# Differencing the values instead of the stick lengths in a stick-breaking attention tail

## The chip, the cores and the metric

The kernel runs on all 8 NeuronCores of one Trainium2 chip, one program with different data on each core. There is no traffic between the cores; a core computes 128 of the 1024 output rows. The metric is the time of the slowest core in microseconds (us). The profile is that of one execution, on its slowest core (core 2). Engines: PE is TensorE (matmuls and transposes), DVE is VectorE, ACT is ScalarE, POOL is GpSimd, SP is the engine that here only issues DMAs, in the order of its program, each after its waits.

## The reference, cut to what matters

One layer with two branches: stick-breaking attention (8 heads of 64) and a gated DeltaNet (4 heads of 128), merged by sigmoid gates and projected. What the change touches is the attention:

```python
def stick_breaking_attention(q, k, v):
    # A[t,s] = beta_ts * prod_{s<j<t}(1 - beta_tj), strictly causal
    ...
        z = jnp.einsum('bhqd,bhkd->bhqk', qb, kb) * scale
        log_keep = jnp.where(valid, jax.nn.log_sigmoid(-z), 0.0)
        later = lax.cumsum(log_keep, axis=3, reverse=True) - log_keep
        w = jnp.where(valid, jnp.exp(jax.nn.log_sigmoid(z) + later), 0.0)
        outs.append(jnp.einsum('bhqk,bhkd->bhqd', w, vb))
```

The weight of key s is a difference of two neighbours: with L[s] the product of (1 - beta) over the keys from s on (the length of stick that is left), w[s] = L[s+1] - L[s], and L is 1 behind the last key.

## The kernel before, in words

The program has three parts on each engine: a start (norm, modulation, first projection), a middle (DeltaNet and the projections of keys and values), and an end (`sp_end`, `pe_end`, `act_end`, `dve_end`), in which the change lies. The order of work on each engine is the order in which these functions are written; engines meet only at semaphores.

In the end part the loop `for h in range(SBH)` runs over the 8 heads. A head takes: scores on PE (`scores`, two heads at a time, z in PSUM); `keep` on ACT (sigmoid of -z into `stick`, 128 queries by 1024 keys); `scan` on DVE (a running product from the last key to the first, in place, which gives L; `floor` keeps it at 1 where a key is not valid); `pieces` on DVE (the differences of neighbouring columns of `stick`, whose column 1024 holds 1, into `wdif`); `flips` on PE (8 transposes of `wdif` into banks 4 and 5); `copy_w` on ACT (2 copies out of PSUM into `wT`); and, for two heads at once, `values` on PE (`wT` against the rows of v in `vrows`).

Between these stand the "own" chunks: 1 MB blocks of weights, numbered o = 0 to 17, each loaded by SP into a ring of five places (`load_own`), rounded by ACT into a high part (`split_hi_own`), whose rest DVE makes into a low part (`split_lo_own`, 128x2048 elements, 2.28 us), and then used by PE in 24 matmuls (`own_unit`, three for each of 8 k-tiles; o = 0 to 13) or in the branch projections (o = 14 to 17). ACT takes each unit's result out of PSUM (`keep_own`), and the next units wait for that. The place of the ring for chunk 9 comes free when unit 4 is through, that for chunk 10 when unit 5 is.

The values come back from DRAM: `rowbuf` holds the projected rows, `spill` writes them to a scratch (`kv_dram`), and `sp_end` reads them into `vrows` in two halves (heads 0 to 3 and 4 to 7), 1 MB each, in the same DMA queue as the own chunks. `values` is the only reader.

The last wait of DVE's head loop is the one of head 7; behind it `branch_dn`, the last `values`, the merge and the output projection (`project_out`) follow on PE up to the end.

Of the kernel before, what the change touches and what calls it, by code (L numbers as in the profile page):

```python
# [37 lines left out]
def hybrid_block(nc, xT, xown, cols, ada1, adag, adab, rows_in, w1, wdn, wkv, wba, wown, const, real, out):  # L38
# [18 lines left out]
    with ctx:  # L57
# [46 lines left out]
        share = r("share", [P, 1])  # L104
        state = r("state", [P, DNH, P])
# [92 lines left out]
        wout = [place(f"wout{n}", at, [P, KT, CHUNK]) for n, at in enumerate((112, 120, 128, 170))]  # L198
        r = Region(128, 136.125)
        stick = [r(f"stick{i}", [P, S + 8]) for i in range(2)]  # L200
# [3 lines left out]
        wdif = [place(f"wdif{i}", 174 + 4 * i, [P, S]) for i in range(2)]  # L204
        wdifr = [place(f"wdifr{i}", 174 + 4 * i, [P, S], F32R) for i in range(2)]
# [10 lines left out]
        kv_dram = nc.dram_tensor("kv_scratch", (4, P, ST, CHUNK), F32, kind="Internal").ap()  # L216
# [79 lines left out]
        def sp_start(sp):  # L296
# [28 lines left out]
            load_kv(sp, 0)  # L325

# [216 lines left out]
        (u_mm, u_ok, kv_split_hi, kv_split_lo) = (sem("kv_" + n) for n in ("u_mm", "u_ok", "hi", "lo"))  # L543
        spilled = [sem(f"spilled{c}") for c in range(4)]
# [1015 lines left out]
        def pool_middle(pool):  # L1560
# [44 lines left out]
        (z_mm, keep_ok, one_ok, scan_ok, dif_ok, t_mm, w_ok, v_mm, floor_ok) = (sem("a_" + n) for n in (  # L1605
            "z_mm", "keep_ok", "one_ok", "scan_ok", "dif_ok", "t_mm", "w_ok", "v_mm", "floor_ok"))
# [12 lines left out]
        def load_own(sp, o):  # L1619
# [12 lines left out]
            elif o == 5:  # L1632
                sp.wait_ge(g["out"], OUT_SUM)
                sp.wait_ge(spilled[3], 16)
            elif o == 6:
                sp.wait_ge(kt_mm, 2 * PAIRS)
            elif o < F0:
                sp.wait_ge(own_mm, o - RING + 1)
            elif o < F0 + 2:
                sp.wait_ge(own_mm, B0)  # L1640
            elif o == F0 + 2:
                sp.wait_ge(dif_ok, SBH)
            else:
                sp.wait_ge(t_mm, 2 * SBH)
# [169 lines left out]
        def keep(act, h):  # L1814

            act.wait_ge(z_mm, h + 1)
            if h >= 2:
                act.wait_ge(dif_ok, h - 1)
            z = psum[:, 2 * (h % 2):2 * (h % 2) + 2, :].rearrange("p a b -> p (a b)")
            nc.scalar.activation(stick[h % 2][:, 0:S], z, ACT.Sigmoid, scale=-1.0).then_inc(keep_ok, 1)  # L1820

        def scan_floor(dve):

            dve.wait_ge(spilled[2], 16)
# [3 lines left out]
        def scan(dve, h):  # L1828

            dve.wait_ge(keep_ok, h + 1)  # L1830
            s_ = stick[h % 2][:, 0:S][:, ::-1]
            nc.vector.tensor_tensor_scan(s_, s_, floor[:][:, ::-1], 1.0, ALU.mult, ALU.max).then_inc(scan_ok, 1)  # L1832

        def pieces(dve, h):

            dve.wait_ge(scan_ok, h + 1)
            if h >= 2:
                dve.wait_ge(t_mm, 2 * (h - 1))
            nc.vector.tensor_tensor(wdif[h % 2][:], stick[h % 2][:, 1:S + 1], stick[h % 2][:, 0:S], ALU.subtract).then_inc(dif_ok, 1)

        def flips(pe, h):
            pe.wait_ge(dif_ok, h + 1)
            for half in range(2):
# [4 lines left out]
                for kb in range(4):  # L1848
                    t = turn_r(bank(4 + half)[:, P * kb:P * kb + P], wdifr[h % 2][:, 512 * half + P * kb:512 * half + P * kb + P])
                t.then_inc(t_mm, 1)  # L1850

        def copy_w(act, h):
            for half in range(2):
# [3 lines left out]
                nc.scalar.copy(wT[:, h % 2, 4 * half:4 * half + 4].rearrange("p k q -> p (k q)"), bank(4 + half)).then_inc(w_ok, 1)  # L1857
# [153 lines left out]

        def sp_end(sp):
# [17 lines left out]
            sp.wait_ge(spilled[3], 16)  # L2030
            sp.dma_start(vrows[:, 1], kv_dram[3]).then_inc(v_in[1], 16)
# [56 lines left out]
        def act_end(act):  # L2088
# [4 lines left out]
            act.wait_ge(one_ok, 2)  # L2093
# [39 lines left out]
        def dve_end(dve):  # L2133
            low_queries(dve, 0)

            for i in range(2):
                nc.vector.memset(stick[i][:, S:S + 1], 1.0).then_inc(one_ok, 1)
# [7 lines left out]
            pieces(dve, 0)  # L2145
# [134 lines left out]
```

## Time and profile before

| | |
|---|---|
| median of 3 runs | 441.4 us (439.12 to 445.3) |
| the profiled execution | 438.65 us |
| its span on core 2, first to last instruction | 436.9 us |
| PE, DVE, ACT busy over the span | 402.1, 283.4, 183.5 us |
| 333.5 to 402.0 us (68.5 us): PE, DVE, ACT busy | 55.74, 64.74, 49.02 us |
| the same stretch: share of the 16 DMA engines | 0.79 |
| 404.0 to 437.0 us (33 us): PE, DVE busy | 28.51, 9.66 us |

The profiled execution lies 1.75 us above its span. "Busy" is the time in which an engine works on an instruction; an engine can be busy and late, or idle without harm. Over the whole span PE is the busiest; in the head loop DVE is. The rows further down come from the views of the same execution: the windows (busy time of each engine in a stretch), the chain of waits (followed back from the last instruction), the timeline of one engine, the groups by line, and the waits.

### The profile page before, as it was taken

The page shows a single profiled execution, that of the slowest core. Times are in us where ns is not written, and L with a number is a line of the kernel's source. Part 1 is how long each engine was busy: PE and PEld are TensorE (multiplying, and loading weights), DVE is VectorE, ACT ScalarE, POOL GpSimd, SP SyncE. Part 2 cuts the span into 40 slices and gives each one's busy share as a digit, 9 for nine tenths or more (in the row PEclk, how much of TensorE's full clock was granted, in tenths as well). Part 3 has the DMA queues.
Part 4 walks back from the last instruction along what each step waited for, and adds up shares of the span by engine and source line. Part 5 has one row for each costly group of instructions (what it writes and reads, how often), then busy time and mean ns, then how long its engine had stood idle before and what let it go on. Part 6 is the DMA issues. An engine that isn't in the chain of part 4 may idle for free.

```text
span 436.9 us, 7890 instructions; the slowest of 8 cores (435.0 to 436.9 us)
## 1 busy us (share of the span) xinstructions
PE 402.1 (92%) x3318; PEld 360.5 (83%) x3318; DVE 283.4 (65%) x438; ACT 183.5 (42%) x350; POOL 74.3 (17%) x33
## 2 busy tenths in 40 slices
PE   5979999999999999899979999999979779995987
PEld 5956777899788988788879989999978678985975
DVE  1558534492629889999973723433588997999332
ACT  2474334453683543214312321413138865767010
POOL 0000000302656232204010710212153000000000
PEclk9999999999999999999999999999998888998999
DMA  7999730040211135674036325053285996758401
GB/s 178 344 292 315 254 100 2 1 146 0 98 49 50 61 133 186 188 243 156 2 98 157 49 98 194 2 163 127 98 287 196 296 289 235 255 201 278 182 0 48
DMA packets 26694, 66.06 MB, mean 151 GB/s; under 512 B 15650, under 2 KB 17698, under 8 KB 20516
## 3 DMA queue, kind: packets, MB, share of 16 engines
q1 hardware_dynamic: 26660, 65.57, 46.9%
q8 instruction: 26, 0.43, 0.4%
q14 instruction: 8, 0.07, 0.1%
HBM read 57.70 MB, written 7.87 MB: 150 GB/s over the span
## 4 chain that ended last, share of the span: by engine, by line
PE 58%; DVE 25%; issue 6%; ACT 5%; DMA 4%; SPq 1%; POOL 0%; DVEq 0%; ACTq 0%
PE psum L239 13%; PE psum L241 12%; PE psum L240 12%; DMA xt<-xT 4%; DVE blocks L1063 3%; PE psum L1994 3%; PE psum L247 3%; DVE cacc L744 3%; DVE stick L1832 3%; DVE outer L1061 2%; DVE own_lo L1664 2%; PE psum L1175 2%; PE psum L1197 2%; ACT own_hi L1656 1%; PE psum L340 1%
## 5 line engine op out<-in xcount | busy, mean ns | idle before, releaser
L239 PE MATMUL psum<-kv_hi,hhi 128*128 128x256 f32 (+1 forms) x256 | 77.3, 302 | 0.0
L240 PE MATMUL psum<-kv_lo,hhi 128*128 128x256 f32 (+1 forms) x256 | 72.8, 285 | 0.0
L241 PE MATMUL psum<-kv_hi,hlo 128*128 128x256 f32 (+1 forms) x256 | 72.8, 284 | 0.0
L239 PEld LDWEIGHTS psum<-kv_hi,hhi 128*128 128x128 f32 x256 | 49.0, 191 | 3.0 <-issue 2.5
L240 PEld LDWEIGHTS psum<-kv_lo,hhi 128*128 128x128 f32 x256 | 49.3, 192 | 0.0
L241 PEld LDWEIGHTS psum<-kv_hi,hlo 128*128 128x128 f32 x256 | 49.1, 192 | 0.0
L239 PE MATMUL psum<-own_hi,hhi 128*128 128x256 f32 x112 | 34.9, 312 | 4.4 <-issue 3.2
L744 DVE SCALAR_TENSOR_TENSOR cacc<-dnT,par,cacc 128x1023 f32<-128x1023 f32 (+2 forms) x24 | 36.5, 1519 | 0.8
L239 PE MATMUL psum<-hhi,w3hi 128*128 128x512 f32 (+1 forms) x96 | 35.1, 366 | 1.4 <-issue 1.4
L241 PE MATMUL psum<-hhi,w3lo 128*128 128x512 f32 (+1 forms) x96 | 34.0, 355 | 0.0
L240 PE MATMUL psum<-hlo,w3hi 128*128 128x512 f32 (+1 forms) x96 | 34.0, 355 | 0.0
L1664 DVE TENSOR_TENSOR own_lo<-own_raw,own_hi 128x2048 fp32r<-128x2048 f32 x14 | 31.7, 2284 | 3.0 <-ACT own_hi L1656 3.0
L240 PE MATMUL psum<-own_lo,hhi 128*128 128x256 f32 x112 | 33.0, 295 | 0.0
L241 PE MATMUL psum<-own_hi,hlo 128*128 128x256 f32 x112 | 32.9, 294 | 0.0
L588 POOL TENSOR_TENSOR kv_lo<-kv_raw,kv_hi 128x2048 fp32r<-128x2048 f32 (+1 forms) x3 | 14.1, 4694 | 94.0 <-ACT kv_hi L583 94.0
L1656 ACT CAST own_hi<-own_raw 128x2048 fp32r<-128x2048 f32 x15 | 28.7, 1915 | 2.3 <-DMA own_raw<-wown 2.3
L1664 POOL TENSOR_TENSOR own_lo<-own_raw,own_hi 128x2048 fp32r<-128x2048 f32 x4 | 18.3, 4573 | 59.9 <-ACT own_hi L1656 45.7
L239 PEld LDWEIGHTS psum<-own_hi,hhi 128*128 128x128 f32 x112 | 22.9, 205 | 6.5 <-issue 6.5
L691 POOL TENSOR_TENSOR w3lo<-w3raw,w3hi 128x1024 fp32r<-128x1024 f32 x8 | 19.9, 2488 | 48.9 <-ACT w3hi L687 48.9
L239 PE MATMUL psum<-hhi,w1hi 128*128 128x512 f32 x64 | 26.4, 413 | 1.5 <-DVE hlo L477 1.5
L329 PE MATMUL psum<-ident 128*128 128x128 f32 x172 | 21.3, 291 | 4.7 <-DMA ones<-const 4.7
L241 PE MATMUL psum<-hhi,w1lo 128*128 128x512 f32 x64 | 25.1, 392 | 0.0
(265 smaller groups left out, 899.1 us busy)
## 6 DMA issues: line engine op xcount, KB each, us to landing
own_raw<-wown SPq DMA_DIRECT2D x18, 1024.0 KB, 6.7
ada<-ada SPq DMA_DIRECT2D x8, 1024.0 KB, 11.6
xt<-xT SPq DMA_DIRECT2D x4, 1024.0 KB, 12.0
kv_raw<-wkv SPq DMA_DIRECT2D x4, 1024.0 KB, 6.3
w3raw<-wdn SPq DMA_DIRECT2D x8, 512.0 KB, 5.2
kv_scratch<-rowbuf SPq DMA_DIRECT2D x4, 1024.0 KB, 8.1
adagb<-adag SPq DMA_DIRECT2D x8, 512.0 KB, 4.6
wout<-wown SPq DMA_DIRECT2D x4, 1024.0 KB, 7.8
```

The costliest lines, as they stand in the source:

```text
L239: nc.tensor.matmul(out_, lh, rh, start=first, stop=False, skip_group_check=True)
L240: nc.tensor.matmul(out_, lh, rl, start=False, stop=False, skip_group_check=True)
L241: return nc.tensor.matmul(out_, ll, rh, start=False, stop=last, skip_group_check=True)
L247: return nc.tensor.transpose(out_.bitcast(F32R), in_, identr[:, :])
L329: nc.tensor.transpose(bank(0)[:, 0:P], ident[:, :], ident[:, :])
L588: subtract(kv_lo[c][:], kv_raw[c][:], cast(kv_hi[c][:]), ALU.subtract).then_inc(kv_split_lo, 1)
L691: nc.gpsimd.tensor_tensor(w3lo[i % 3][:], w3raw[i % 3][:], cast(w3hi[i % 3][:]), ALU.subtract).then_inc(w3_lo, 1)
L744: f = nc.vector.scalar_tensor_tensor(out=acc[:, j:], in0=raw[:, 0:S - j], scalar=tap(DNH + t, TAPS - 1 - j), in1=acc[:, j:], op0=ALU.mult, ...
L1063: ch(nc.vector.tensor_tensor(blocks[:, 0, 0:k, k + 1:32], blocks[:, 0, 0:k, k + 1:32], new, ALU.add))
L1656: copy(own_hi[slot(o)][:], own_raw[slot(o)][:]).then_inc(own_hi_ok[o % 2], 1)
L1664: subtract(own_lo[slot(o)][:], own_raw[slot(o)][:], cast(own_hi[slot(o)][:]), ALU.subtract).then_inc(own_lo_ok[o % 2], 1)
L1832: nc.vector.tensor_tensor_scan(s_, s_, floor[:][:, ::-1], 1.0, ALU.mult, ALU.max).then_inc(scan_ok, 1)
```

## The change

The sum over keys of (L[s+1] - L[s]) v[s] is written in another way, by moving the difference to the values: with v[-1] = 0 it is the sum over s of (L[s] - 1) (v[s-1] - v[s]). So the stick lengths themselves are transposed, ACT subtracts 1 where it copies them out of PSUM, and the values are differenced once for all heads.

- `pieces` goes (8 instructions on DVE), and with it `wdif`, the column of ones and the extra wait; `flips` reads `stick` and waits for the scan.
- `copy_w` is an activation with a bias column (`minus_one`, -1) instead of a copy.
- `value_steps` is new on DVE, once for each half of the values, at h = 0 and h = 3: it subtracts `vrows` from `vprev`, 128x2048 elements, in place.
- `vprev` is the values one row up. Since rows are on partitions, it is read from DRAM by a second DMA of 1 MB per half: the scratch for v has one more row, `spill` writes the last partition once more into row 0, one block on, and SP writes zeros for its first block early in the program.
- `vprev` has one buffer, so the loads of the second half wait until the first `value_steps` is through (`load_values`).
- Two of the output weights change places, and their loads wait for other semaphores.

```diff
-        kv_dram = nc.dram_tensor("kv_scratch", (4, P, ST, CHUNK), F32, kind="Internal").ap()
+        kv_dram = nc.dram_tensor("kv_scratch", (2, P, ST, CHUNK), F32, kind="Internal").ap()
+        v_dram = nc.dram_tensor("v_scratch", (2, P + 1, ST, CHUNK), F32, kind="Internal").ap()
...
             load_kv(sp, 0)
+            sp.wait_ge(state_ok, 1)
+            for c in range(2):
+                sp.dma_start(v_dram[c, 0:1, 0:1], state[0:1, 0:2, :].rearrange("p h d -> p (h d)")).then_inc(spilled[2 + c], 16)
...
-            sp.dma_start(kv_dram[c], rowbuf[:, BUF[c]]).then_inc(spilled[c], 16)
+            if IS_V[c]:
+                sp.dma_start(v_dram[c - 2, 1:P + 1], rowbuf[:, BUF[c]]).then_inc(spilled[c], 16)
+                sp.dma_start(v_dram[c - 2, 0:1, 1:ST], rowbuf[P - 1:P, BUF[c], 0:ST - 1]).then_inc(spilled[c], 16)
+            else:
+                sp.dma_start(kv_dram[c], rowbuf[:, BUF[c]]).then_inc(spilled[c], 16)
...
-        def pieces(dve, h):
-            dve.wait_ge(scan_ok, h + 1)
-            if h >= 2:
-                dve.wait_ge(t_mm, 2 * (h - 1))
-            nc.vector.tensor_tensor(wdif[h % 2][:], stick[h % 2][:, 1:S + 1], stick[h % 2][:, 0:S], ALU.subtract).then_inc(dif_ok, 1)
+        def value_steps(dve, c):
+            dve.wait_ge(v_in[c], 16 * 2)
+            nc.vector.tensor_tensor(vrows[:, c], vprev[:], vrows[:, c], ALU.subtract).then_inc(dv_ok, 1)
...
-            pe.wait_ge(dif_ok, h + 1)
+            pe.wait_ge(scan_ok, h + 1)
...
-                nc.scalar.copy(wT[:, h % 2, 4 * half:4 * half + 4].rearrange("p k q -> p (k q)"), bank(4 + half)).then_inc(w_ok, 1)
+                nc.scalar.activation(wT[:, h % 2, 4 * half:4 * half + 4].rearrange("p k q -> p (k q)"), bank(4 + half), ACT.Identity,
+                                     bias=minus_one[:, 0:1]).then_inc(w_ok, 1)
...
-            pe.wait_ge(v_in[c], 16)
+            pe.wait_ge(dv_ok, c + 1)
...
+        def load_values(sp, c):
+            sp.wait_ge(spilled[2 + c], VS)
+            if c:
+                sp.wait_ge(dv_ok, 1)
+            else:
+                sp.wait_ge(red_ok, 4)
+                sp.wait_ge(kn_ok, 4)
+            sp.dma_start(vrows[:, c], v_dram[c, 1:P + 1]).then_inc(v_in[c], 16)
+            sp.dma_start(vprev[:], v_dram[c, 0:P]).then_inc(v_in[c], 16)
...
-            sp.wait_ge(spilled[2], 16)
-            sp.dma_start(vrows[:, 0], kv_dram[2]).then_inc(v_in[0], 16)
+            load_values(sp, 0)
             for o in range(7, 9):
                 load_own(sp, o)
-            sp.wait_ge(spilled[3], 16)
-            sp.dma_start(vrows[:, 1], kv_dram[3]).then_inc(v_in[1], 16)
+            load_values(sp, 1)
...
                 if h + 1 < SBH:
                     scan(dve, h + 1)
-                    pieces(dve, h + 1)
+                if h in (0, 3):
+                    value_steps(dve, h // 3)
```

On DVE, at head 0 of the loop, this stood before (`stick_196` and `wdif_199` are head 1's; the last two rows are the low parts of chunks 5 and 6; in brackets the semaphores that a row waits for):

```order
L1664 TENSOR_TENSOR own_lo_187<-own_raw_181,own_hi_175 128x2048 [waits own_lo0,own_hi0]
L1832 SCALAR_TENSOR_TENSOR stick_196<-stick_196,floor 128x1024 [waits a_keep_ok]
L1839 TENSOR_TENSOR wdif_199<-stick_196 128x1024 [waits a_scan_ok]
L1724 TENSOR_TENSOR outer<-qrow 128x256 [waits own_ok]
L1725 TENSOR_REDUCE ssa<-outer 128x4 [waits dve_chain]
L1248 TENSOR_TENSOR sso<-sso,ntq 128x4 [waits g_out]
L1664 TENSOR_TENSOR own_lo_188<-own_raw_182,own_hi_176 128x2048 [waits own_lo1,own_hi1]
L1664 TENSOR_TENSOR own_lo_189<-own_raw_183,own_hi_177 128x2048 [waits own_lo0,own_hi0]
```

And this stands there now:

```order
L1676 TENSOR_TENSOR own_lo_188<-own_raw_182,own_hi_176 128x2048 [waits own_lo0,own_hi0]
L1844 SCALAR_TENSOR_TENSOR stick_197<-stick_197,floor 128x1024 [waits a_keep_ok]
L1849 TENSOR_TENSOR vrows<-vprev,vrows 128x2048 [waits v_in0]
L1736 TENSOR_TENSOR outer<-qrow 128x256 [waits own_ok]
L1737 TENSOR_REDUCE ssa<-outer 128x4 [waits dve_chain]
L1259 TENSOR_TENSOR sso<-sso,ntq 128x4 [waits g_out]
L1676 TENSOR_TENSOR own_lo_189<-own_raw_183,own_hi_177 128x2048 [waits own_lo1,own_hi1]
L1676 TENSOR_TENSOR own_lo_190<-own_raw_184,own_hi_178 128x2048 [waits own_lo0,own_hi0]
```

Where the difference of head 1 stood, an instruction now stands that waits for two DMAs (`v_in0`), ahead of the low parts of chunks 5 and 6.

On SP's queue this stood before, from chunk 6 to chunk 10 (chunk 6 is the first row, chunks 7 and 8 the third and fourth, chunks 9 and 10 the last two):

```order
L1648 DMA own_raw_183<-wown 128x2048 [waits a_kt_mm]
L2027 DMA vrows<-kv_scratch 128x2048 [waits spilled2,own_mm]
L1648 DMA own_raw_179<-wown 128x2048 [waits own_mm]
L1648 DMA own_raw_180<-wown 128x2048 [waits own_mm]
L2031 DMA vrows<-kv_scratch 128x2048 [waits spilled3]
L2033 DMA gate<-g_scratch 128x1024 [waits gate_out]
L1648 DMA own_raw_181<-wown 128x2048 [waits own_mm]
L1648 DMA own_raw_182<-wown 128x2048 [waits own_mm]
```

And this stands there now:

```order
L1660 DMA own_raw_184<-wown 128x2048 [waits a_kt_mm]
L2030 DMA vrows<-v_scratch 128x2048 [waits kn_red_ok,kn_kn_ok,spilled2,own_mm]
L2031 DMA vprev<-v_scratch 128x2048
L1660 DMA own_raw_180<-wown 128x2048 [waits own_mm]
L1660 DMA own_raw_181<-wown 128x2048 [waits own_mm]
L2030 DMA vrows<-v_scratch 128x2048 [waits a_dv_ok,spilled3]
L2031 DMA vprev<-v_scratch 128x2048
L2052 DMA gate<-g_scratch 128x1024 [waits gate_out]
L1660 DMA own_raw_182<-wown 128x2048 [waits own_mm]
L1660 DMA own_raw_183<-wown 128x2048 [waits own_mm]
```

Two transfers of 1 MB are added, one of them ahead of chunks 7 and 8, and the second half of the values waits for DVE (`a_dv_ok`) with the gate and chunks 9 and later behind it.

## Rows read from the trace of the kernel before

**Rows 1.** Windows: us; busy PE, PEld, DVE, ACT, POOL; PEclk, DMA share, GB/s.

```profile
335.00:365.00 30.00, 23.33 (x173) 21.71 (x172) 29.45 (x34) 21.22 (x36) 0.00 (x0) 0.83 0.94 297
380.00:385.00 5.00, 5.00 (x50) 4.62 (x48) 4.97 (x3) 2.53 (x5) 0.00 (x0) 1.00 0.65 220
```

**Rows 2.** Chain of waits in order of time: start us, us, what.

```profile
346.94 0.47 PE psum L239
...
353.92 1.09 ACT wT L1857 x2
...
356.81 0.94 ACT stick L1820
...
358.34 3.61 PE psum L1874 x32
361.95 0.51 PE psum L239
...
367.40 1.81 ACT own_hi L1656
369.23 0.96 DVE own_lo L1664
```

**Rows 3.** Timeline of DVE at three places: start us, us, what.

```profile
336.90 1.22 DVE L1839 TENSOR_TENSOR wdif<-stick 128x1024 f32<-128x1024 f32 x1
338.04 2.28 DVE L1664 TENSOR_TENSOR own_lo<-own_raw,own_hi 128x2048 fp32r<-128x2048 f32 x1
340.24 2.28 DVE L1832 TENSOR_TENSOR_SCAN stick<-stick,floor 128x1024 f32<-128x1024 f32 x1
342.56 1.23 DVE L1839 TENSOR_TENSOR wdif<-stick 128x1024 f32<-128x1024 f32 x1
343.70 0.42 DVE L1724 TENSOR_TENSOR outer<-qrow 128x256 f32<-128x256 f32 x1
...
373.76 1.23 DVE L1839 TENSOR_TENSOR wdif<-stick 128x1024 f32<-128x1024 f32 x1
...
377.56 4.48 DVE L1664 TENSOR_TENSOR own_lo<-own_raw,own_hi 128x2048 fp32r<-128x2048 f32 x2
...
400.35 1.23 DVE L1839 TENSOR_TENSOR wdif<-stick 128x1024 f32<-128x1024 f32 x1
```

**Rows 4.** One line's instructions: count, ns min/median/max, first and last start.

```profile
L1839 DVE TENSOR_TENSOR wdif<-stick x8: 1215/1226/1228, 336.9 to 400.4; 128x1024 f32<-128x1024 f32 x8
```

**Rows 5.** DMA issues by line, each with its landing: values 0, chunk 7, values 1.

```profile
L2027 SPq DMA_DIRECT2D vrows<-kv_scratch x1: 378/378/378, 333.6 to 333.6; - x1
DMA to landing us min/median/max: 10.0/10.0/10.0
...
L1648 SPq DMA_DIRECT2D own_raw<-wown x1: 328/328/328, 334.6 to 334.6; - x1
DMA to landing us min/median/max: 11.9/11.9/11.9
...
L2031 SPq DMA_DIRECT2D vrows<-kv_scratch x1: 710/710/710, 337.9 to 337.9; - x1
DMA to landing us min/median/max: 17.9/17.9/17.9
```

**Rows 6.** Timeline of ACT at chunk 9, and of PE at unit 11.

```profile
361.01 1.90 ACT L1656 CAST own_hi<-own_raw 128x2048 fp32r<-128x2048 f32 x1 [2.25 <-DMA own_raw<-wown]
...
380.47 0.39 PE L239 MATMUL psum<-own_hi,hhi 128*128 128x256 f32 x1
```

**Rows 7.** ACT by line: a copy out of PSUM, and activations with a bias column.

```profile
L1857 ACT COPY wT<-psum x16: 586/592/622, 339.6 to 402.9; 128x512 f32<-128x512 f32 x16
...
L424 ACT ACTIVATE hhi<-xt,shift x9: 705/1151/1152, 31.8 to 72.9; 128x1024 fp32r<-128x1024 f32 x7, 128x512 fp32r<-128x512 f32 x2
```

**Rows 8.** Waits of SP's queue: line, releaser, us in total, times, longest.

```profile
SPq L683 <- PE psum L241: 74.6, 5, 36.4
SPq L1648 <- PE psum L1197: 5.3, 1, 5.3
```

More of the change, by code:

```diff
@@ L104, in hybrid_block @@
         share = r("share", [P, 1])
+        minus_one = r("minus_one", [P, 1])
         state = r("state", [P, DNH, P])
@@ L197, in hybrid_block @@
         own_lo = [place(f"own_lo{i}", at + 8, [P, KT, CHUNK], F32R) for i, at in enumerate(OWN_AT)]
-        wout = [place(f"wout{n}", at, [P, KT, CHUNK]) for n, at in enumerate((112, 120, 128, 170))]
+        wout = [place(f"wout{n}", at, [P, KT, CHUNK]) for n, at in enumerate((112, 120, 170, 128))]
         r = Region(128, 136.125)
-        stick = [r(f"stick{i}", [P, S + 8]) for i in range(2)]
+        stick = [r(f"stick{i}", [P, S]) for i in range(2)]
+        stickr = [place(f"stickr{i}", 128 + 4 * i, [P, S], F32R) for i in range(2)]
         qsq = outer
         floor = place("floor", 170, [P, S])
-        wdif = [place(f"wdif{i}", 174 + 4 * i, [P, S]) for i in range(2)]
-        wdifr = [place(f"wdifr{i}", 174 + 4 * i, [P, S], F32R) for i in range(2)]
+        vprev = place("vprev", 174, [P, ST, CHUNK])
         r = Region(72, 104)
@@ L543, in hybrid_block @@
         (u_mm, u_ok, kv_split_hi, kv_split_lo) = (sem("kv_" + n) for n in ("u_mm", "u_ok", "hi", "lo"))
+        VS = 16 * 3
         spilled = [sem(f"spilled{c}") for c in range(4)]
@@ L1604, in hybrid_block @@
         QS_SUMS, QS_TABLE, QS_NORMED, QS_MM, QS_HI, QS_LO = 1, 2, 3, 4, 5, 6
-        (z_mm, keep_ok, one_ok, scan_ok, dif_ok, t_mm, w_ok, v_mm, floor_ok) = (sem("a_" + n) for n in (
-            "z_mm", "keep_ok", "one_ok", "scan_ok", "dif_ok", "t_mm", "w_ok", "v_mm", "floor_ok"))
+        (z_mm, keep_ok, one_ok, scan_ok, dv_ok, t_mm, w_ok, v_mm, floor_ok) = (sem("a_" + n) for n in (
+            "z_mm", "keep_ok", "one_ok", "scan_ok", "dv_ok", "t_mm", "w_ok", "v_mm", "floor_ok"))
         (silu_ok2, og_ok, o_mm, o_hi, o_lo, dn_ok, sb_mm, y_ok2, yt_mm, yt_ok, f_ok) = (sem("f_" + n) for n in (
@@ L1633, in load_own @@
                 sp.wait_ge(g["out"], OUT_SUM)
-                sp.wait_ge(spilled[3], 16)
+                sp.wait_ge(spilled[3], VS)
             elif o == 6:
@@ L1641, in load_own @@
             elif o == F0 + 2:
-                sp.wait_ge(dif_ok, SBH)
+                sp.wait_ge(scan_ok, SBH)
+                sp.wait_ge(dv_ok, 2)
             else:
@@ L1817, in keep @@
             if h >= 2:
-                act.wait_ge(dif_ok, h - 1)
+                act.wait_ge(t_mm, 2 * (h - 1))
             z = psum[:, 2 * (h % 2):2 * (h % 2) + 2, :].rearrange("p a b -> p (a b)")
-            nc.scalar.activation(stick[h % 2][:, 0:S], z, ACT.Sigmoid, scale=-1.0).then_inc(keep_ok, 1)
+            nc.scalar.activation(stick[h % 2][:], z, ACT.Sigmoid, scale=-1.0).then_inc(keep_ok, 1)
         def scan_floor(dve):
-            dve.wait_ge(spilled[2], 16)
+            dve.wait_ge(spilled[2], VS)
             nc.vector.memset(floor[:, 0:S - P], 0.0)
@@ L1848, in flips @@
                 for kb in range(4):
-                    t = turn_r(bank(4 + half)[:, P * kb:P * kb + P], wdifr[h % 2][:, 512 * half + P * kb:512 * half + P * kb + P])
+                    t = turn_r(bank(4 + half)[:, P * kb:P * kb + P], stickr[h % 2][:, 512 * half + P * kb:512 * half + P * kb + P])
                 t.then_inc(t_mm, 1)
@@ L2092, in act_end @@
             act.preload_act_table_set("sigmoid_and_others")
-            act.wait_ge(one_ok, 2)
+            act.wait_ge(one_ok, 1)
             keep(act, 0)
@@ L2134, in dve_end @@
             low_queries(dve, 0)
-            for i in range(2):
-                nc.vector.memset(stick[i][:, S:S + 1], 1.0).then_inc(one_ok, 1)
+            nc.vector.memset(minus_one[:], -1.0).then_inc(one_ok, 1)
             for n in range(2 * PAIRS - 2):
@@ L2144, in dve_end @@
                 low_keys(dve, n)
-            pieces(dve, 0)
             split_lo_own(dve, 4)
```

3 lines of the change are left out of this document (1 added, 2 removed).

## The prediction

> **What bounds the kernel now.** I read the windows first. In the 30 us of [rows 1] that hold the first heads, DVE works 29.45 us, PE 23.33, ACT 21.22, and the DMA engines are at 0.94: two resources are full there, not one. Later, in the second row, PE and DVE are both full and the DMA engines are not. DVE's list is short: 8 scans, 8 differences of 1.226 us each [rows 4], the low parts of the own chunks at some 2.28, and small work.
>
> A busy engine is not yet the bound, so I read the chain of waits next [rows 2]. The reader should see that it leaves DVE: from 346.94 (unit 5 on PE, which waited for DVE's low part of chunk 5) to 369.23 (the low part of chunk 10) it runs through PE and ACT alone: unit 5, taking its result out, a high part, the two copies of head 1 (353.92), a high part, the sigmoid of head 3 (356.81), the turned queries, `values` (358.34), unit 7 (361.95), the copies of head 2, the high part of chunk 10 (367.40). That is 22.3 us in which DVE, busy as it is, sets nothing, and each piece stands behind the one before in program order. So what is worth something is what DVE does ahead of the low part of chunk 5, between 369.23 and unit 11 on PE (380.47, [rows 6]), and behind the last high part, at head 7.
>
> **The change, part by part.** Sums are made against the profiled execution, 438.65 us, 0.6% below the median of the runs (441.4).
>
> *DVE's account.* Removed: 8 x 1.226 = 9.8 us [rows 4]. Added: two instructions of 128x2048 elements with two inputs from SBUF; the nearest row has that shape, the low part at 2.28 us [rows 3], and 4.48 for two in a row: 4.56 us. Net -5.2 us, if none of it waits.
>
> *The first value step waits for its loads.* It stands at h = 0 behind the scan of head 1. That scan began at 340.24 behind the first difference, which took its place from 336.90 to 338.04 [rows 3]; without it the scan begins 1.14 earlier and ends at 341.4. The step needs `vrows` and `vprev`. The load of the values was issued at 333.6 behind chunk 6 and landed 10.0 later, at 343.6 [rows 5]. Nothing in the change issues it earlier, so even this one comes 2.2 us after DVE is ready. `vprev` is issued right behind it, 1.05 MB more in a full queue. How long such a transfer takes there: from the landing of the values at 343.6 to that of chunk 9 at 361.0 (where ACT's wait for it ends, [rows 6]) 4.5 transfers landed (chunks 7 and 8, the second values, the half-size gate, chunk 9): 3.87 us each. Lower end: chunk 7, issued at 334.6, landed at 346.5, 2.9 after the values. Upper end: the second values, issued at 337.9, landed at 355.8, two transfers after chunk 7: 4.65 each [rows 5]. I take 3.87, which is the mean over just this queue, and get `vprev` at 347.5 (346.5 to 348.2). So DVE idles some 6 us, in a stretch where it had no hole.
>
> The Trainium skill, on the page "HBM Reference", sections "Specifications (TRN2)" and "Access", puts a core's share at about 358 GB/s when both cores of a pair stream, which would be an estimated 2.9 us for a transfer and a sum some 1 us lower, 443.4; the 297 GB/s of [rows 1] at a DMA share of 0.94 speak against that rate here.
>
> *What stands behind it on DVE.* The sums of the queries, then the low parts of chunks 5 and 6. Before, the sums began at 343.70. Now they begin at 347.5 + 2.2 (the step, less the 0.08 by which the next one overlaps it) = 349.7: 6.0 us late (5.0 to 6.7). Unit 5 on PE, which followed the low part at once, is as late, and with it the 22.3 us of the chain. The two differences saved ahead of the step are in this number already; those of heads 2 and 3 lie in the chain's cover and give nothing. PE starts unit 5 from a stop as before, so I let its clock be the same.
>
> *The copies.* 16 copies at 0.592 us become activations with a bias column. Nearest rows: those of `hhi` with such a column take 0.705 for 128x512 from SBUF [rows 7], so at most 0.11 more each; the lower end is nothing, since the work is one pass over the same elements. Of the chain's copies three pairs count, heads 1, 2 and 5: 0 to 0.6 us, I take 0.5, near the row with a column.
>
> *From chunk 10 to unit 11.* The difference of head 4 at 373.76 gives back 1.15, and the second value step takes 2.2: +1.05. Its loads (below) are there by then. The low part of chunk 11 ended at 377.56 + 2.28 = 379.8 and PE took unit 11 at 380.47, so 0.6 of it was free: +0.4. From unit 11 to the low part of chunk 16, PE's units 11 to 13 (PE is full, [rows 1]) and ACT's copies and high parts set the pace again, and the two differences there give nothing.
>
> *Head 7.* The last difference at 400.35 stood between the scan and the transposes; it goes: -1.15. Everything behind it waits for that or for PE.
>
> *At no cost, and what covers it.* The zeros of SP's start are issued ahead of loads that wait up to 36.4 us for PE [rows 8]. The extra row of `spill` is issued before a wait of 5.3 us [rows 8]; it can delay the load of chunk 5 a little, whose high part stands on ACT behind the sigmoids of heads 0 and 1; without that cover the delay would still end ahead of the first value step, which waits anyway and stands ahead of that chunk's low part. `keep` waits for transposes that ACT's copies have already waited for. The output weights are read only behind the merge.
>
> Sum: +6.0 + 0.5 + 0.4 - 1.15 = +5.75, so 444.4 us against the profiled execution; with the ends of the transfer and of the copies 442.9 to 445.3. Against the median it would be 447.1. I give 445.5, between the two.
>
> **The rivals.**
>
> *DVE alone sets the pace, and the later savings pay the wait back.* Then only its account counts: 6.1 of waiting, +4.56, -9.8: +0.9, 439.5 us. For it: DVE works 64.74 of the 68.5 us of the head loop. Against it: the 22.3 us of the chain without DVE, and PE, which is full too from 380 to 385 us [rows 1], when unit 11 has begun. 0.20.
>
> *Own chunks come late: the other side.* SP now holds the second values, `vprev`, the gate and chunks 9 and later until the first step is through at 349.7. Chunks 7 and 8 are still landing then, so the queue does not run dry, but 7.5 transfers stand between the first values and chunk 10 where 5.5 stood. At 3.87 each chunk 10 lands at 343.6 + 7.5 x 3.87 = 372.6. ACT comes to its high part at 367.40 + 6.4 = 373.8. So there is 1.2 us of room, and it decides from 4.03 us a transfer; each further tenth costs 0.75 us less what ACT is later too. At the upper end, 4.65, chunk 10 lands at 378.5 against 374.6: +3.9 on top of +6.6, or 449.2, and from the median 451.9, 2.4% slower. For it: two DMAs of 1 MB more in a stretch at 0.94, and ACT already waited 2.25 for chunk 9. 0.15.
>
> *The step does not wait.* If `vprev` were there by 341.4, the account of DVE and the chain both gain: -5.2, 433.4. The values alone landed at 343.6; only a load issued some 6 us earlier would do it. 0.05.
>
> **How the numbers follow.** Forecast 0.60, the pay-back 0.20, late chunks 0.15, no wait 0.05. The range reaches from the pay-back (439.5) to the late chunks counted between their two bases (451): 439.5 to 451. A measurement of this kernel tells about 2% from no change. The forecast, the pay-back and the third rival (-1.2%) all lie within that; late chunks go over it. Slower by over 2% 0.15, within 2% 0.82, faster by over 2% 0.03.
>
> **What would show it.** In the changed kernel DVE should idle some 6 us ahead of the first value step, until a DMA (`vprev`), and not ahead of the second; that step 2.3 us; unit 5 on PE near 353; 22 to 23 us from there to the low part of chunk 10, near 375.6; a copy into `wT` 0.6 to 0.7; chunk 9's landing near 369; DVE with holes of some 3 us in all between units 11 and 13; head 7's transposes near 407. I am wrong if `vprev` lands within 3 us of 341.4, if the chain from unit 5 gets shorter, or if ACT waits for chunk 10 or 11.

## The result, and the profile after

The changed kernel took 447.09 us (median of 6 runs, 443.99 to 449.37), the kernel before beside it 440.54 (6 runs, 439.12 to 445.91): a ratio of 1.0121, interval 1.0061 to 1.0181. It is slower, by less than 2%; 445.5 us and "within 2%" were forecast. The profiled execution took 448.19 us against 438.65. A ratio compares the fast runs of both kernels and a median takes them all; I call a run undisturbed if every core has a mean clock of at least 0.965 in it.

The first view is that of the cores (span, mean granted clock). The changed kernel:

```profile
core 0: 438.9 us, clock 0.973
core 1: 446.4 us, clock 0.958
core 2: 438.5 us, clock 0.973
core 3: 444.0 us, clock 0.965
core 4: 443.4 us, clock 0.965
core 5: 437.7 us, clock 0.973
core 6: 444.2 us, clock 0.965
core 7: 437.6 us, clock 0.973
```

The kernel before, two of its cores (all eight lie between 435.0 and 436.9 us):

```profile
core 1: 435.7 us, clock 0.976
...
core 6: 436.4 us, clock 0.977
```

The cores are no longer alike, so the slowest core's profile alone misleads. I took each core apart at the scan of head 0, the first scan on DVE. What lies ahead of it is the same work in both kernels but for the zeros and the extra spill row; what lies behind it I call the tail. All times in us, after less before:

| | predicted | mean of 8 cores | core 6 | core 1 (slowest) |
|---|---|---|---|---|
| start of the first scan | 0 | +1.8 | +1.5 | +9.5 |
| first scan to low part of chunk 5 | +6.0 | +3.95 (11.04 to 14.99) | +6.00 | +4.31 |
| to low part of chunk 10 | +0.5 (copies, with one pair below) | +0.36 (23.71 to 24.06) | +0.87 | -2.06 |
| to low part of chunk 11 | +0.4 | +0.93 (8.33 to 9.25) | +0.92 | +0.93 |
| to low part of chunk 16 | 0 | -0.38 (18.26 to 17.88) | -0.37 | -0.38 |
| to the scan of head 7 | 0 | 0 | 0 | 0 |
| to the end | -1.15 | -1.08 (39.59 to 38.51) | -1.11 | -1.57 |
| tail | +5.75 | +3.78 (103.13 to 106.91) | +6.31 | +1.23 |

Two things came together. The tail is longer on every core, by the wait that was forecast. And the slowest core began its head loop 9.5 us late, by something else. Windows of core 1 (columns as in [rows 1]) show what:

```profile
240.00:245.00 5.00, 3.96 (x96) 3.75 (x96) 2.38 (x2) 0.91 (x3) 4.95 (x2) 1.00 0.39 61
245.00:250.00 5.00, 5.00 (x133) 4.71 (x127) 2.22 (x5) 2.31 (x4) 3.99 (x3) 0.55 0.01 3
...
260.00:265.00 5.00, 5.00 (x32) 4.66 (x32) 0.68 (x1) 0.58 (x1) 0.00 (x0) 0.50 0.01 3
```

Core 2 of the same execution, which started in time:

```profile
240.00:245.00 5.00, 5.00 (x84) 4.87 (x85) 2.64 (x3) 0.74 (x2) 3.45 (x2) 1.00 0.25 39
245.00:250.00 5.00, 5.00 (x230) 4.78 (x224) 4.50 (x7) 2.96 (x7) 3.99 (x2) 1.00 0.03 7
```

From 245 us on core 1's clock is at 1.2 GHz (0.55, then 0.50), and in five equally busy microseconds PE does 133 matmuls instead of 230. Just ahead PE had stood still, waiting for a DMA of the middle part (PE, core 1):

```profile
243.84 2.52 PE L1092 MATMUL psum<-X,inv 32*32 32x32 f32 x128 [1.04 <-DMA X<-i_scratch]
```

Cores 3, 4 and 6 have a smaller stretch of the kind, a clock of 0.83 from 30 to 40 us, and start 1.5 to 2.7 us later than before.

In the tail, core 2 is the core of [rows 1] and starts within 0.4 us of it:

```profile
335.00:365.00 30.00, 20.34 (x159) 19.09 (x158) 25.89 (x30) 19.58 (x34) 0.00 (x0) 0.83 0.95 318
380.00:385.00 5.00, 4.47 (x54) 4.26 (x55) 5.00 (x4) 2.66 (x3) 0.00 (x0) 1.00 0.69 246
```

DVE, full in [rows 1] with 29.45, now stands still for 4 us of the first stretch, and PE does 3 us less in it.

Now the wait, on DVE's timeline of core 1:

```profile
346.46 2.28 DVE L1844 TENSOR_TENSOR_SCAN stick<-stick,floor 128x1024 f32<-128x1024 f32 x1
353.15 2.29 DVE L1849 TENSOR_TENSOR vrows<-vprev,vrows 128x2048 f32<-128x2048 f32 x1 [4.41 <-DMA vprev<-v_scratch]
355.36 0.42 DVE L1736 TENSOR_TENSOR outer<-qrow 128x256 f32<-128x256 f32 x1
356.22 4.49 DVE L1676 TENSOR_TENSOR own_lo<-own_raw,own_hi 128x2048 fp32r<-128x2048 f32 x2
...
380.66 2.28 DVE L1844 TENSOR_TENSOR_SCAN stick<-stick,floor 128x1024 f32<-128x1024 f32 x1
382.86 2.27 DVE L1849 TENSOR_TENSOR vrows<-vprev,vrows 128x2048 f32<-128x2048 f32 x1
```

In [rows 3] the sums follow the second scan by 3.46 us (340.24 to 343.70); here it is 8.90. The second step waits for nothing, on any core. Core 6 is the core that shows the forecast best; its DVE:

```profile
348.95 2.29 DVE L1849 TENSOR_TENSOR vrows<-vprev,vrows 128x2048 f32<-128x2048 f32 x1 [6.10 <-DMA vprev<-v_scratch]
352.02 4.49 DVE L1676 TENSOR_TENSOR own_lo<-own_raw,own_hi 128x2048 fp32r<-128x2048 f32 x2
...
376.36 2.29 DVE L1676 TENSOR_TENSOR own_lo<-own_raw,own_hi 128x2048 fp32r<-128x2048 f32 x1 [3.58 <-ACT own_hi L1668]
```

By cores 0 to 7 the first step waits 3.38, 4.41, 2.66, 5.19, 6.30, 2.40, 6.10 and 2.00 us.

The chain of waits on core 1 (start us, us, what), against [rows 2]:

```profile
350.13 8.47 issue
358.61 0.55 PE psum L241
...
365.39 1.27 ACT wT L1867 x2
366.67 1.79 ACT own_hi L1668
368.45 0.94 ACT stick L1832
...
369.86 1.90 PE psum L1885 x32
371.75 0.32 PE psum L241
...
387.45 1.90 PE psum L1885 x32
389.35 0.73 issue
390.08 0.35 PE psum L241
...
403.08 0.68 ACT wT L1867
403.76 1.80 ACT own_hi L1668
405.58 2.29 DVE own_lo L1676
407.87 2.21 DVE stick L1844
410.13 1.26 PE psum L249 x8
```

From unit 5 (358.61) to unit 7 (371.75) these are the pieces of before in the same order, and at head 7 the transposes follow the scan at once. Between the two the way is another: from 372 to 400 the chain stays on PE and ACT, where before it went through DVE from 369.23 on (the low parts of chunks 10 and 11, scans, differences). DVE comes in once there: PE stands still from 389.35 to 390.08, and the low part of chunk 11 ends at 389.98. In the first part one piece differs: `values` takes 1.90 where [rows 2] have 3.61 (3.00 on core 1 of before). That is the clock: before, the stretch over it (358 to 362.5 on core 2) is at 1.2 GHz (0.50); on core 1 now 369.5 to 372 is at 2.4 GHz (1.00). Ahead of that PE had stood still from 350 to 358.5 but for 0.13 us. It is 1.1 of the 2.06 that core 1 gained between the low parts of chunks 5 and 10 against its own trace of before. On core 6 `values` takes 3.28, and its chain is not shorter.

The changed operations on core 1, by line (count, ns min/median/max):

```profile
L1867 ACT ACTIVATE wT<-psum,minus_one x16: 677/687/707, 346.9 to 411.5; 128x512 f32<-128x512 f32 x16
L1849 DVE TENSOR_TENSOR vrows<-vprev,vrows x2: 2265/2278/2292, 353.2 to 382.9; 128x2048 f32<-128x2048 f32 x2
```

### The profile page after: what moved, and what is told of

Same layout as the page of the kernel before. It is cut to its first block, busy times and chain, and to the rows that moved or that the text cites. A ratio compares the mean times of both kernels' runs of the same rounds, so it can differ in the third digit from the quotient of the medians.

```text
span 446.4 us, 7885 instructions; the slowest of 8 cores (437.6 to 446.4 us)
## 1 busy us (share of the span) xinstructions
PE 407.2 (91%) x3318; PEld 365.7 (82%) x3318; DVE 276.2 (62%) x431; ACT 184.9 (41%) x350; POOL 75.8 (17%) x33
## 4 chain that ended last, share of the span: by engine, by line
PE 68%; DVE 17%; issue 5%; ACT 4%; DMA 3%; SPq 2%; ACTq 0%; DVEq 0%
PE psum L241 15%; PE psum L243 13%; PE psum L242 13%; PE psum L334 4%; DVE outer L1072 3%; PE psum L2005 3%; PE psum L249 3%; DVE cacc L755 3%; DVE blocks L1074 2%; PE psum L1186 2%; PE psum L1208 2%; DMA i_scratch<-blocks 1%; PE psum L1821 1%; PE psum L345 1%; PE psum L1222 1%
## 5 line engine op out<-in xcount | busy, mean ns | idle before, releaser
L241 PE MATMUL psum<-kv_hi,hhi 128*128 128x256 f32 (+1 forms) x256 | 78.7, 308 | 0.0
L242 PE MATMUL psum<-kv_lo,hhi 128*128 128x256 f32 (+1 forms) x256 | 74.0, 289 | 0.0
L243 PE MATMUL psum<-kv_hi,hlo 128*128 128x256 f32 (+1 forms) x256 | 73.9, 289 | 0.0
L241 PEld LDWEIGHTS psum<-kv_hi,hhi 128*128 128x128 f32 x256 | 50.2, 196 | 3.2 <-issue 2.6
L242 PEld LDWEIGHTS psum<-kv_lo,hhi 128*128 128x128 f32 x256 | 50.4, 197 | 0.0
L243 PEld LDWEIGHTS psum<-kv_hi,hlo 128*128 128x128 f32 x256 | 50.2, 196 | 0.0
L241 PE MATMUL psum<-own_hi,hhi 128*128 128x256 f32 x112 | 34.5, 308 | 10.3 <-issue 9.2
L755 DVE SCALAR_TENSOR_TENSOR cacc<-dnT,par,cacc 128x1023 f32<-128x1023 f32 (+2 forms) x24 | 33.5, 1395 | 0.8
L594 POOL TENSOR_TENSOR kv_lo<-kv_raw,kv_hi 128x2048 fp32r<-128x2048 f32 (+1 forms) x3 | 14.1, 4697 | 93.1 <-ACT kv_hi L589 93.1
L702 POOL TENSOR_TENSOR w3lo<-w3raw,w3hi 128x1024 fp32r<-128x1024 f32 x8 | 20.9, 2607 | 48.5 <-ACT w3hi L698 48.5
L334 PEld LDWEIGHTS psum<-ident 128*128 128x128 f32 x172 | 21.0, 152 | 5.5 <-DMA ones<-const 5.5
```

Source lines behind the costliest of these rows:

```text
L241: nc.tensor.matmul(out_, lh, rh, start=first, stop=False, skip_group_check=True)
L242: nc.tensor.matmul(out_, lh, rl, start=False, stop=False, skip_group_check=True)
L243: return nc.tensor.matmul(out_, ll, rh, start=False, stop=last, skip_group_check=True)
L334: nc.tensor.transpose(bank(0)[:, 0:P], ident[:, :], ident[:, :])
L594: subtract(kv_lo[c][:], kv_raw[c][:], cast(kv_hi[c][:]), ALU.subtract).then_inc(kv_split_lo, 1)
L702: nc.gpsimd.tensor_tensor(w3lo[i % 3][:], w3raw[i % 3][:], cast(w3hi[i % 3][:]), ALU.subtract).then_inc(w3_lo, 1)
```

## The experiments

The account that was tested: the tail grows by the first step's wait for `vprev`, carried through the PE and ACT chain, and what DVE saves beside that chain is worth nothing. Rivals: the hold of SP's queue behind the first step is the cost; the copies with a bias are; or the early parts (zeros, extra row) and not the wait. Each tail below is the mean over the cores of one profile, with its ends. "Chunk 5" and "chunk 10" are the starts of their low parts after the first scan.

**1. The kernel before, unchanged (before_again).** No edit.

> The kernel before, unchanged, to see the granted clock and span of every core in several runs. In the profiled execution of before all cores had a clock of 0.975 to 0.977 and began the head loop (first scan) at 331.4 to 333.5 us; in that of the changed kernel four cores began 1.5 to 9.5 us later, after stretches at half clock far ahead of the first changed wait. Theory A, these stretches come by chance: here too some cores in some runs show 0.97 or less, and the slowest core of such a run is 3 to 8 us longer. Theory B, the change causes them: here all cores stay at 0.974 to 0.978 in all runs. Ratio 1.000 +- 0.006 by both.

Measured: ratio 1.0131, interval 1.0037 to 1.0226, against its own twin. In the profile the first scans stand at 332.1 to 343.7, with low clocks on four cores:

```profile
core 0: 440.7 us, clock 0.957
core 1: 440.0 us, clock 0.957
...
core 5: 435.6 us, clock 0.975
core 6: 445.4 us, clock 0.919
core 7: 447.7 us, clock 0.914
```

Three kinds of low clock are in it. Cores 6 and 7 are granted 0.81 from 200 to 330 us. Core 2, which starts at 335.7, has the stretch of 0.83 from 30 to 40 us that cores 3, 4 and 6 of the changed kernel have. And cores 0 and 1 have a low clock in the tail itself; the window behind 400 us, on core 0 of the first profile of before and then of this one:

```profile
400.00:436.00 36.00, 31.36 (x207) 28.70 (x206) 11.61 (x22) 3.20 (x8) 0.00 (x0) 0.93 0.26 79
400.00:436.00 36.00, 34.77 (x203) 31.71 (x204) 11.32 (x21) 3.21 (x8) 0.00 (x0) 0.76 0.28 80
```

Their tails are 108.62 and 107.42, as long as in the changed kernel, where the other six cores have 101.69 to 104.14. So none of the three needs the change, one set of runs can come out 1.3% off, and a tail too is to be read with its clock. Core 1's kind, a fall to 0.50 behind the wait for `X`, is not in this profile (core 2 waits 0.84 us for `X`, and its clock stays at 1.00). From here on I go by the tail, and the ratio only says how much of it is left in the time.

**2. The early parts alone (upstream).** Before, with the zeros, the extra row and the values read from the new scratch, without `vprev`:

```diff
+            for c in range(2):
+                sp.dma_start(v_dram[c, 0:1, 0:1], state[...]).then_inc(spilled[2 + c], 16)
...
+                sp.dma_start(v_dram[c - 2, 0:1, 1:ST], rowbuf[P - 1:P, BUF[c], 0:ST - 1]).then_inc(spilled[c], 16)
```

> Before, with only the early parts of the change: the two writes of zeros, the extra row of the spill, and the values read back from the new scratch; differences and tail as before. Theory A (half-clock stretches by chance): ratio 1.000 +- 0.006, the head loop begins at 331 to 334 us on most cores, tail from first scan to end 103.1 us on the mean of the cores, as before. Theory B (the early DMAs shift PE's idle times and cost clock): ratio 1.006 to 1.012, several cores at 0.97 or less in most runs, head loop 1.5 us or more late on half of the cores.

Measured: ratio 0.9968 (0.9905 to 1.0032), tail 102.55 (101.80 to 102.97) against 103.13 before. No cost is seen in either, and the four undisturbed runs take 439.48 to 440.12, the five of before beside them 439.42 to 440.74. Three cores start late, at 340.8 to 343.5, each behind a wait of PE for `X` (1.13, 1.02 and 2.29 us) and with a clock of 0.50 to 0.53 from 245 to 265: core 1's kind.

**3. The first values loaded ahead of chunk 6 (early).**

```diff
-            load_own(sp, 6)
             sp.wait_ge(own_mm, 2)
             load_values(sp, 0)
+            load_own(sp, 6)
```

> The changed kernel with the loads of the first values and of their neighbours one place earlier in SP's queue, ahead of chunk 6. They should be issued near 326 instead of 333.5 and be there before the scan of head 1 ends, so the first value step waits for nothing. My account (the wait is what costs; the savings lie beside the chain through PE and ACT, and what is left is +0.4 for the second step, +0.5 for the copies, -1.2 for head 7): tail from first scan to end 102 to 103.5 us on the mean of the cores, against 103.1 before and 106.9 in the changed kernel. Rival (VectorE sets the pace, the wait aside): -5.2 us, tail near 98. Rival (something else of the change costs, such as the second loads behind the step or the copies): tail 105 or more.

Measured: ratio 1.0003 (0.9922 to 1.0085); no wait at either step on any core; chunk 5 at 10.83; tail 102.54 (102.27 to 103.09). DVE of core 1:

```profile
337.39 2.28 DVE L1844 TENSOR_TENSOR_SCAN stick<-stick,floor 128x1024 f32<-128x1024 f32 x1
339.60 2.27 DVE L1849 TENSOR_TENSOR vrows<-vprev,vrows 128x2048 f32<-128x2048 f32 x1
```

This settles the first half: without the wait the tail falls by 4.4 from the changed kernel's 106.91. And it settles the second: against before only 0.6 is gained, though DVE now does 5.2 us less and never waits for values. The rest of the saving lies beside the chain.

**4. A plain copy (copy).** The 1 is not subtracted.

```diff
-                nc.scalar.activation(wT[...], bank(4 + half), ACT.Identity, bias=minus_one[:, 0:1])
+                nc.scalar.copy(wT[...], bank(4 + half))
```

> The changed kernel with a plain copy in place of the activation with a bias column, so the 1 is not subtracted from the weights. Copies of 0.59 instead of 0.687 us. My account: 0.2 us less in each of the pairs of heads 1, 2 and 5, which lie on the chain, so 0.3 to 0.6 us less tail than the changed kernel at the same wait. Rival (copies lie beside other work): no difference in the tail.

Measured: ratio 1.012 (0.9948 to 1.0291), tail 106.92 (105.80 to 108.89) against 106.91. The two are equal by chance: the first step waits longer here, so chunk 5 comes at 15.44 against 14.99, and what follows it is shorter by 0.44 (91.48 against 91.92). From the low part of chunk 11 to that of 16, where head 5's pair stands, it is 17.70 against 17.88; from chunk 5 to chunk 10, with the pairs of heads 1 and 2, 24.07 against 24.06; from the scan of head 7 to the end 38.25 against 38.51, but there the changed kernel itself has 38.26 in its second profile (8). So 0.18 us of the copies is seen for certain, and 0.44 at the most.

**5. The step behind the low parts of chunks 5 and 6 (late).**

```diff
-                if h in (0, 3):
-                    value_steps(dve, h // 3)
+                if h == 3:
+                    value_steps(dve, 1)
...
                     split_lo_own(dve, o)
+                if h == 0:
+                    value_steps(dve, 0)
```

> The changed kernel with the first value step moved behind the low parts of chunks 5 and 6 on DVE; loads as in the changed kernel. My account (what counts is what stands ahead of the low part of chunk 5): that low part 8.6 us after the first scan on every core (11.0 before, 12.9 to 17.2 in the changed kernel), unit 5 and the chain behind it as much earlier, tail from first scan to end 100 to 101.5 us on the mean of the cores; the step itself still waits up to 2 us for its load on some cores, and nobody waits for that. Rival (the wait only moves, since DVE stands still as long): tail 103 or more.

Measured: ratio 1.0047 (0.9976 to 1.0117). Chunk 5 at 8.63 as expected, but chunk 10 at 37.1 to 39.6 and the tail 105.44 (103.93 to 106.54): my expectation missed. ACT of core 2 shows why, at the high part of chunk 9:

```profile
364.22 1.90 ACT L1668 CAST own_hi<-own_raw 128x2048 fp32r<-128x2048 f32 x1 [10.52 <-DMA own_raw<-wown]
367.44 1.91 ACT L1668 CAST own_hi<-own_raw 128x2048 fp32r<-128x2048 f32 x1
```

Chunk 9 is queued on SP behind the second values, and those wait for the first step: they are issued 15.4 to 16.4 us after the first scan (12.2 to 16.5 in the changed kernel, 4.4 before). Chunk 9 lands after 31.9 to 34.2 us, no earlier than in the changed kernel (30.4 to 33.7; before 25.1 to 27.5), while ACT is ready for it 9.0 to 10.8 us ahead of that. It is the rival of the late own chunks, brought about by an earlier chain.

**6. Both edits (early_late).**

> Both: loads of the first values ahead of chunk 6, and the first value step behind the low parts of chunks 5 and 6. My account: no wait of DVE for a load, low part of chunk 5 at 8.6 us, tail 100 to 101.5 us on the mean of the cores, the same as with the step moved alone, since there the wait was hidden already. Rival (loads matter by themselves): 1 us or more less than with the step moved alone.

Measured: ratio 1.0067 (1.0011 to 1.0122), chunk 5 at 8.62, chunk 10 at 35.0 to 40.7, tail 104.84 (101.95 to 108.55). The same miss; core 3:

```profile
367.89 1.90 ACT L1668 CAST own_hi<-own_raw 128x2048 fp32r<-128x2048 f32 x1 [9.97 <-DMA own_raw<-wown]
```

**7. Both, and the second step between the low parts of chunks 9 and 10 (moved).**

```diff
                     split_lo_own(dve, o)
+                    if o == 9:
+                        value_steps(dve, 1)
```

> Both, and the second value step moved from the scan of head 4 to between the low parts of chunks 9 and 10, where DVE idled 0.9 to 2.7 us for a high part of ACT. My account: from the low part of chunk 10 to that of chunk 11 7.1 instead of 9.25 us, of which PE gives back all but some 0.6 to 1.5 (its own path to unit 11 is that long); tail 99 to 100.5 us, 3 to 4 below before, and the whole kernel at 0.99 to 0.995 of before as far as the spread of the runs lets that be seen. Rival (VectorE sets the pace): tail 98, as the busy time of the differences less the steps says (103.1 - 5.2).

Measured: ratio 1.0046 (0.9998 to 1.0094), chunk 10 at 36.5 to 41.5, tail 104.30 (102.12 to 106.52). It missed for the same reason. The second step did what was expected of its new place: chunk 10 to chunk 11 takes 7.04 (7.1 expected, 9.25 in the changed kernel), and 1.8 of the 2.2 us are still there at chunk 16.

**8. The changed kernel again (after_again).** No edit.

> The changed kernel, unchanged, beside the same runs of before as the others. If the longer tail alone moved the measured ratio, it is 1.005 to 1.013 again; if chance stretches at half clock make most of the difference of two sets of runs, it can be anything from 0.995 to 1.02, but the tail is 106 to 108 us on the mean of the cores and longer by the wait of the first value step, core by core.

Measured: 445.71 us (12 runs) against 443.75 (35 runs), ratio 1.0094 (1.0055 to 1.0133), tail 107.70 (104.44 to 109.33), waits of 1.88 to 6.34 us. The slowdown repeats. Its size is clearer in the undisturbed runs: eleven here take 444.09 to 446.24, the fourteen of before beside them 438.25 to 439.74, and the medians are 6.4 us apart (1.5%); the three of the first set took 443.99 to 445.99. The runs were sorted by clock only after the fact.

**9. The second values behind chunk 11 (queue).** This takes chunks 9 to 11 out of the hold and leaves the first step where it is.

```diff
-            load_values(sp, 1)
...
                 load_own(sp, o)
+                if o == 11:
+                    load_values(sp, 1)
```

> The changed kernel with the loads of the second values and of their neighbours moved in SP's queue from ahead of the gate to behind chunk 11, so that chunks 9 to 11 do not stand behind the first value step and 2 MB more. My account (in the changed kernel the chain behind unit 5 sets the low part of chunk 10, and chunk 10 is there in time): tail from first scan to end as in the changed kernel at the same wait of the first step, 106 to 108 us on the mean of the cores. Rival (the held queue costs in the changed kernel too): 105 or less.

Measured: ratio 1.0156 (1.0123 to 1.0188), tail 107.03 (105.05 to 108.94), waits 2.53 to 5.56. Nothing is gained: in the changed kernel itself the hold is hidden, and the rival falls there.

**10. The late step with that queue (late_queue).** Edits 5 and 9.

> The first value step behind the low parts of chunks 5 and 6, and the second loads behind chunk 11. If the held chunks 9 and 10 are what kept the gain from the kernel with the step moved alone (low part of chunk 10 at 37 to 40 us instead of 32), the low part of chunk 10 comes at 33 to 35 us and the tail is 100.5 to 102.5 us; chunks 7 and 8, behind the first values in the queue, may now be waited for by 1 to 2 us. Rival (the DMA engines are simply full, whatever the order): low part of chunk 10 at 37 or later, tail 104 or more.

Measured, one run: 442.21 us, chunk 10 at 30.1 to 34.5, tail 101.24 (98.80 to 105.26). The same release that was worth nothing in 9 takes 4.2 off the tail of 5. The second step now waits 0.5 to 2.0 on most cores.

**11. All three (early_late_queue).** Edits 3, 5 and 9.

> First loads ahead of chunk 6, first step behind the low parts of chunks 5 and 6, second loads behind chunk 11. My account: no wait for a load at either step, chunks 7 to 10 there when ACT comes, low part of chunk 5 at 8.6 us and of chunk 10 at 32.3 to 33.5, tail 99.5 to 101.5 us on the mean of the cores, 2 to 3.5 below before; ratio 0.992 to 0.997, if the spread of the runs lets it be seen. Rival (VectorE sets the pace): tail 98. Rival (full DMA engines): 103 or more.

Measured: 440.42 against 440.25, ratio 0.9979 (0.9929 to 1.003), no wait at a step, tail 102.11 (98.82 to 106.42). Cores 0 and 1 have a low clock in the tail again, 0.81 from 400 to 436 us, and tails of 106.42 and 106.01; the other six have 100.74 in the mean.

**12. And the gate's load behind chunk 12 (early_late_queue2).**

```diff
+                if o == 12:
+                    sp.wait_ge(gate_out, 16)
+                    sp.dma_start(gate[:], g_dram.to_broadcast([P, D])).then_inc(gate_in, 16)
```

> As the third, with the gate's load moved from ahead of chunk 9 to behind chunk 12 too (it is read only at the end). My account: half a transfer less ahead of chunk 9, which is no longer the bound: tail within 0.5 us of the third's. Rival (chunk 9 or 10 still late): 1 to 2 us less than the third's.

Measured: 439.47, ratio 0.9973 (0.9926 to 1.002), tail 101.45 (100.25 to 102.42): 5.5 below the changed kernel's and 1.7 below that of before. By the ratio it cannot be told from before. The undisturbed runs lie a little below: six of 12 take 437.39 to 438.94 and six of 11 take 436.47 to 439.97, against 439.11 to 440.25 in twelve of before. That the gate's load adds anything is not shown: the six cores of 11 with a usual clock have the shorter tail.

## Why the prediction was right or wrong, point by point

- **The first step waits for `vprev`, and the wait goes through.** Right, and shown by 3. The size was wrong as one number for all cores: 6.0 was forecast, measured are 2.00 to 6.30, and the low part of chunk 5 is late by 1.9 to 6.2, 3.95 in the mean. The term that was mis-sized is the landing of `vprev`, 14.0 us after the first scan in the forecast: it came after 9.8 to 14.1, 11.9 in the mean. The values landed 7.0 to 10.0 after the first scan where 10.1 was taken from one core, core 2 in [rows 5], and `vprev` 2.5 to 4.2 behind them, 3.3 in the mean where 3.87 was taken. Before, core 2 was the later of cores 2 and 3, and had the longer transfer of the two (10.0 against 7.5). Of the later cores of a pair three come near the sum (3, 4 and 6: +5.09, +6.20 and +6.00, core 1 +4.31); the others are at +1.9 to +3.3. Core 2 itself, now the earlier one, is at +2.56.
- **The signs of being wrong.** Two of the three that were named did come. On cores 2, 5 and 7 `vprev` lands within 3 us of the point where DVE is ready (2.66, 2.40, 2.00). On core 1 the chain behind unit 5 gets shorter, by 2.06, 1.1 of it by PE's clock, which the prediction let be the same. ACT waits for chunk 9 on every core (1.36 to 3.73; 0 to 2.25 before), but for chunk 10 or 11 on none, so the third did not come.
- **The transfer.** On core 4 of the changed kernel the loads landed (vrows 9.8 after 334.6, `vprev` 13.7 after 334.9) 4.2 us apart, within the 2.9 to 4.65 that were given; on cores 0 and 7 they are 2.5 and 2.7 apart, below that. The Trainium skill's "HBM Reference", section "Specifications (TRN2)", gives about 358 GB/s with both cores of a pair streaming; core 6 moved 313 GB/s from 343 to 351 us at a DMA share of 1.01, below that figure, and 383 from 366 to 370 us at 0.99, above it.
- **22 to 23 us of chain.** Measured 24.06 in the mean, 23.71 before; both from the low part of chunk 5, and 22.0 on core 6 from unit 5 (354.41), as in the forecast. Right that DVE's savings in it are worth nothing (3). On core 6 the forecast marks stand close: chunk 9's high part at 368.55 (369 forecast), the low part of chunk 10 at 376.36 (375.6), with a start 1.5 later. The hole of its DVE is 2.29 (some 3 forecast), and it stands ahead of the low part of chunk 16, behind unit 13 and not between units 11 and 13.
- **Copies.** Right in the instruction: 687 ns against 592 in [rows 7], within 0.6 to 0.7. The Trainium skill, "ScalarE: Activation LUTs", section "What ACT_TABLE_LOAD costs", puts some 93 ns on an operand of one column; the trace has 95. Mis-sized on the path: 0.5 forecast, 0.18 seen for certain and 0.44 at the most (4).
- **The second step.** It stretches chunk 10 to chunk 11 by 0.93 and the next stretch gives 0.38 back, of which the copies had added 0.18: +0.55 with them, +0.37 without, against 0.4. That PE waits for the low part of chunk 11, as was worked out, the trace of core 1 shows (389.35 to 390.08).
- **Head 7.** -1.08 against -1.15: right.
- **The rivals.** DVE alone did not set the pace: with no wait at all (3) the tail lies 0.6 below before, where that account would give some 5. The late chunks did not bite in the changed kernel (9: nothing gained; core 6's ACT waits 1.57 for chunk 9 and not for chunk 10), but they did as soon as the chain came earlier (5 to 7, released in 10).
- **The total.** In the profiled execution the time lay near the forecast by another way than the one worked out: the slowest core, core 1, had +1.2 in the tail and +9.5 ahead of it, a term that the prediction did not have. Core 6 alone, with its start of before, would have ended near the 444.4 of the sum (444.2 - 1.5 + 1.75 = 444.45), but it is the core that fits best. In the undisturbed runs the sum holds better than the mean tail would let one think: +6.4 us (8) against +5.75. The second profile of the changed kernel is of such a run, and its slowest cores, 4 and 6, start late (334.9 and 334.7), wait long (6.07 and 5.69) and have tails of 109.2. So on the cores that set the time nearly the whole 6 us count. That the prediction read its landing from a core that started late was luck: it gave no reason for the choice.

What stays open: what brings about the fall behind the wait for `X`. It stands on 7 of the 96 cores in the twelve profiles with the zeros and the extra row, and on none of 16 in the two without; at the same rate 1.2 would be expected there, so the profiles can't tell whether the change makes it likelier. The runs without a profile can say more, as each has the span and clock of every core. The late cores of 2 and 3 have 443.2 to 446.4 us at 0.950 to 0.961; in the 81 runs of before that stand beside the experiments, 33 of 648 cores lie within these bounds. So by this reading the kernel before has such cores too, though no trace of one is kept. In the 18 runs of the changed kernel (first set and 8) three of 144 cores show the like, 446.4 to 447.5 us at 0.953 to 0.958. These numbers give no sign that the change makes it likelier. What stands besides is the tail: in the four profiles with the forecast's wait (the changed kernel twice, 4 and 9) it is 106.91 to 107.70, in the two of the kernel before 103.13 and 104.11, the latter with the two cores of low clock.

## What to carry to other kernels

An instruction put into a busy engine's list costs by what it waits for and what is queued behind it, not by its length: 9.8 us removed and 4.6 added made the tail 3.8 us longer in the mean and some 6 on the slowest cores, because the new instruction waited for a load that nobody had moved. Removing that wait gave back only the loss; a gain, of 1 to 2 us in the tail, came only when both the step left the path of the chain and the loads that wait for it left the queue of the chunks. Take transfers from several cores before you size a wait by one.

## What the runs showed of the hardware that was not expected

The first step's wait goes by pairs of cores. In the four profiles that have it, the core of a pair (0 and 1, 2 and 3, and so on) that came to the step later waited longer in 14 of 16 pairs, and in the other two both came within 0.25 us. In the changed kernel the two waits of a pair sum to 7.8, 7.9, 8.7 and 8.1 us, however unequal they are; over all four profiles the sums spread from 6.9 to 11.0. Before, the load of the first values landed after 10.4 and 7.2, 10.0 and 7.5, 8.8 and 10.3, 10.2 and 7.3 us on cores 0 to 7, again longer on the later core. That the two share a limit is a reading of these numbers; no run had one core of a pair alone.

A short wait of PE was followed by a loss several times as long. On the seven cores of core 1's kind PE waited 1.02 to 2.29 us for `X`, the clock then was 0.50 to 0.54 from 245 to 255 us and 0.50 from there to 265, though PE was busy all through, and the first scan began at 340.8 to 343.5 us; on the other cores it began at 330 to 336, but for the two that were granted 0.81 in experiment 1. Three other cores waited for `X` by 0.51, 0.68 and 0.84 us and kept 1.00. So on the ten cores with such a wait the fall goes with the longer ones; that the wait is its cause no edit has tested. The same `values` took 1.90 us at 1.00 and 3.61 at 0.50.
